# A one-core layer kernel: normalised rows kept in the residual's place, nine expert weight parts requested before the first gather, expert 0's weights freed by halves

## The chip, the cores and the metric

The kernel runs on one core of a Trainium2 chip. The metric is the device time of one execution in microseconds; before the change it is 1081.06 us, the median of 3 runs (1080.77 to 1083.02).

## The reference

One layer of a streaming encoder (an attention mixer and a gated linear mixer, merged, then a mixture of experts) over 512 prompt frames and 32 sample frames, 544 tokens of width 1024, all in float32. The part that the change touches, cut to what matters:

```python
x = x + merged @ w_out                      # residual after the mixers
h2 = rmsnorm(x, g_norm_ffn)
# hier_moe(h2): a group of 4, then 2 of its 8 experts for each token, 32 experts
out = (silu(xb @ w_gate[e]) * (xb @ w_up[e])) @ w_down[e]    # 1024 -> 512 -> 1024
y = segment_sum(out * w_buf[:, None], tok_buf)
x = x + y
return rmsnorm(x, g_norm_final)
```

The weights of the 32 experts are 6 MB each.

## The kernel before

Each engine has its own instruction list, written out by hand, and semaphores order the lists. Tokens lie in five row blocks: four of 128 and one of 32 (`NT` = 5, `ROWS`).

**Dense part.** TensorE makes all projections as split float32r products (`product`, line 1075), the last being `("wo", 7)`. SP issues the weight loads and GpSimd splits the weights. The new residual is summed transposed in `yT`, with its row sums and logits. Then `x2_rows(i)` (line 1467) turns block i back into PSUM, and ScalarE reads each block twice: `normed_row(i)` (line 2019) writes it times the inverse root mean square into `h2`, and `plain_row(i)` (line 2024) copies it into `X` (x_rows in the profile). Blocks 0 and 3 go through one pair of PSUM banks, blocks 1 and 4 through one slot of `proj` and block 2 through the other. SP stores the `h2` blocks to `token_rows` in DRAM (line 859).

**Routing.** VectorE picks two experts per token; TensorE counts ranks with products of 0/1 matrices (lines 1477 to 1484, then line 1497 for the slot maps); VectorE writes the first 128 gather indices `gidx` (line 2538). In TensorE's list `x2_rows(4)` stands behind the rank products.

**Experts.** Expert n takes 64 slots, and two experts make a pair. GpSimd gathers a pair's 128 rows from `token_rows` into `xsb` (line 962); the first gather waits for all five stored blocks and for `gidx`. TensorE turns them (line 1559), VectorE scales them into `xsT` (line 2586), and then `up` (lines 1533 and 1535) multiplies by the gate and up weights, in 8 steps, each a gate and an up product side by side, ScalarE takes silu, VectorE multiplies, TensorE turns the hidden rows, and `down` (lines 1549, 1550) follows. In a pair: up(0), turn; up(1), down(0), the transposes of the next pair's rows, turn; down(1) comes after the next up. GpSimd scatters each result to `expert_out` (line 967), and the final combination adds it to `X`.

**Weights.** Three sets of three parts (gate, up, down) of 2 MB form a ring; `load_expert(s, part, e)` (line 846) loads part `part` of expert e into set s. Where this text says (1,2) it means set 1, part 2. SP's order before: (0,0) (0,1) (0,2) (1,0) (1,1) once the merged inputs are complete; (2,0) after the last dense product; the five row stores, each once its `h2` block is there; (1,2) after all five blocks are turned; (2,1) and (2,2) after the first gather has landed (`xs_loaded`). Then expert 3's (0,0) and (0,1) after `up_done` 1, and from there `next_weights`: gate and up of the next set after the next `up_done`, the down part after `down_done`. `h2` lies over the ends of the ring, where (2,1) and (2,2) are.

Of the kernel before, what the change touches and what calls it, by code (L numbers as in the profile page):

```python
# [29 lines left out]
P = 128  # L30
# [283 lines left out]
def _build(nc, t, ctx):  # L314
# [160 lines left out]

    F_ = Region(MG)
    h2 = F_("h2", [P, NT, D])


    K_ = Region(RING)  # L480
# [11 lines left out]
    PART = 16384  # L492
    assert K_.at + PART >= HT and K_.at + 6 * PART <= YT and K_.at + 7 * PART <= MG and W_.at >= F_.at
    RT = W_.at
# [60 lines left out]
    gate_rows_done = sem("gate_rows_done")  # L555
    picks_ready = sem("picks_ready")
    half_loaded = [sem(f"half_loaded{n}") for n in range(3)]
    last_y = sem("last_y")
# [199 lines left out]
    def _(sp):  # L758
# [96 lines left out]
        sp.wait_ge(proj_done, OUT_INDEX["wo", 7] + 1)  # L855
        load_expert(2, 0, 2)
        for i in range(NT):
            sp.wait_ge(h2_ready, i + 1)
            sp.dma_start(rows[i * P:i * P + ROWS[i], :], h2[0:ROWS[i], i, :]).then_inc(rows_stored, 16)
        sp.wait_ge(x2_turned, 7 + NT)  # L860
        load_expert(1, 2, 1)

        sp.wait_ge(xs_loaded, 16)
        load_expert(2, 1, 2)
        load_expert(2, 2, 2)

# [8 lines left out]

        full, rest = divmod(NE - NSETS - 3, 2 * NSETS)
        sp.wait_ge(up_done, 1)
        for part in range(2):
            load_expert(0, part, NSETS)
        with sp.Fori(0, full) as it:  # L880
# [141 lines left out]
    def _(pe):  # L1022
# [433 lines left out]
        def x2_rows(i):  # L1456

            r = ROWS[i]
            if i in (0, 3):
                if i:  # L1460
                    pe.wait_ge(x2_copied, 1)
                out = bank[:, 0:2, :]
            else:
                _, slot = take("x2", i)
                out = proj[:, slot, :, :]
            for j in range(8):
                mm = pe.transpose(out[0:r, j // 4, (j % 4) * P:(j % 4 + 1) * P], yT[:, j, i * P:i * P + r], ident)
            mm.then_inc(x2_turned, 1)

        for i in range(4):  # L1470
            x2_rows(i)
# [13 lines left out]
        mm.then_inc(ranks_done, 1)  # L1485
        x2_rows(4)

# [29 lines left out]

        pe.wait_ge(x2_copied, NT)
        unread(2)
# [8 lines left out]

        def up(s, cols, wg, wu, done, half=None):
            for k in range(KD):  # L1530
                if half and k in (0, KD // 2):
                    half(k)
                pe.matmul(proj[0:SLOTS, s, 0, :], xsT[:, k, cols], wg[:, k * FF:(k + 1) * FF],  # L1533
                          start=(k == 0), stop=(k == KD - 1))
                mm = pe.matmul(proj[64:64 + SLOTS, s, 0, :], xsT[:, k, cols], wu[:, k * FF:(k + 1) * FF],  # L1535
                               start=(k == 0), stop=(k == KD - 1))
            mm.then_inc(done, 1)

# [28 lines left out]
        def pair(it, m):  # L1567
            pe.wait_ge(xsT_copied, it * NSETS + m + 1)
            if first_pair(it, m):
                pe.wait_ge(picks_ready, 1)  # L1570
            for s in range(2):
                u = 2 * m + s
                w = we[u % NSETS]
                for part in range(2):
                    pe.wait_ge(we_loaded[u % NSETS][part], it * 32 + 16 * (u // NSETS) + 16)
                up(s, slice(s * SLOTS, (s + 1) * SLOTS), w[0], w[1], up_done)
                if u or not first_pair(it, m):
                    go_down(it, u - 1)
                if s:
                    turn_rows(it * (16 * NSETS) + 16 * m + 32)  # L1580
                pe.wait_ge(consts_set, 1)
                pe.wait_ge(act_done[s], it * NSETS + m + 1)
                turn_hidden(s, hT2_done)
# [61 lines left out]
        def up_half(k):  # L1645
# [3 lines left out]
            for part in range(2):  # L1649
                if k:  # L1650
                    pe.wait_ge(half_loaded[part], 16)
                else:
# [36 lines left out]
    def _(act):  # L1689
# [326 lines left out]
        def normed_row(i):  # L2016
            r = ROWS[i]
            act.wait_ge(x2_turned, 7 + i + 1)
            nc.scalar.mul(h2[0:r, i, :].rearrange("p (a b) -> p a b", a=2), x2_source(i)[0:r], st_x[0:r, 4, i:i + 1])\
                .then_inc(h2_ready, 1)  # L2020

        def plain_row(i):
            r = ROWS[i]
            nc.scalar.copy(X[0:r, i, :].rearrange("p (a b) -> p a b", a=2), x2_source(i)[0:r]).then_inc(x2_copied, 1)
            if i not in (0, 3):
                act.wait_ge(x2_copied, i + 1)
                act.sem_inc(proj_read[OUT_INDEX["x2", i] % 2], 1)

        normed_row(0)
        plain_row(0)  # L2030
        normed_row(1)
        plain_row(1)
        for i in range(2, NT):
            normed_row(i)
        for i in range(2, NT):
            plain_row(i)
        for n in range(2):
            act.wait_ge(rt_exp_in, n + 1)
            v = (rG, rd)[n]
            nc.scalar.activation(v, v, ACT.Exp).then_inc(rt_exp_out, 1)  # L2040


# [39 lines left out]
    def _(dve):  # L2082
# [568 lines left out]
        def low_rows(s):  # L2651
            dve.wait_ge(last_y, s + 1)
            v.scalar_tensor_tensor(yo_lo[:, s, :], proj[:, s, 1, :], last_slots[:, s:s + 1], yo_hi[:, s, :].bitcast(F32),
                                   ALU.mult, ALU.subtract).then_inc(low_y, 1)

        def add_gated(i, c):
            r = ROWS[i]
# [70 lines left out]
```

## Time and profile before

| | |
|---|---|
| time, median of 3 runs | 1081.06 us (1080.77 to 1083.02) |
| profiled execution, its own time | 1079.51 us |
| its span, first to last instruction | 1077.7 us |
| mean granted TensorE clock | 0.966 of full |
| TensorE busy | 981.8 us (91%) |
| VectorE, ScalarE, GpSimd busy | 383.3, 286.1, 210.0 us |
| HBM read, written | 256.12 MB, 18.17 MB |

The busy times are averages over stages of different kinds, so they don't say what sets the end. What does is read from the rate of the DMA engines over the span, from the chain that ended last, from the waits of the queue that requests the weights, and from the time lines around the passage from the dense part to the experts. PE is TensorE's matmuls, PEld its weight loads, DVE VectorE, ACT ScalarE, POOL GpSimd, SP the queue engine; we is an expert weight part.

### The profile page before, as it was taken

How to read it: one execution, taken by the hardware profiler on the slowest of the kernel's cores; microseconds unless marked ns; L12 is line 12 of the kernel's file. 1: busy time of each engine (PE TensorE's matmuls, PEld its weight loads, DVE VectorE, ACT ScalarE, POOL GpSimd, SP SyncE). 2: the span in 40 equal slices, each digit the busy share in tenths (PEclk: the TensorE clock that was granted, in tenths of full speed). 3: DMA queues.
4: the chain of work that ended last, by engine and by line, in shares of the span. 5: the costliest groups of instructions: out<-in, count | busy, mean ns of one | idle time of the engine just before them, and what ended most of it. 6: DMA issues, size and time to landing. Idle time of an engine off the chain costs nothing.

```text
span 1077.7 us, 15220 instructions
## 1 busy us (share of the span) xinstructions
PE 981.8 (91%) x6267; PEld 682.0 (63%) x6267; DVE 383.3 (36%) x752; ACT 286.1 (27%) x492; POOL 210.0 (19%) x121
## 2 busy tenths in 40 slices
PE   9999999999999999999999999888788778987885
PEld 6986888889989999999995333333333333333332
DVE  7244834434787443312435122111111111111118
ACT  5435535544576621222204000000000000000012
POOL 0321222222312253433310011110110111011000
PEclk9999999999999999999999999999998999888898
DMA  9342432122121333433658999999999999999994
GB/s 222 95 92 78 132 94 60 42 77 69 51 60 30 101 87 88 157 94 98 243 241 331 411 428 426 423 426 429 427 428 426 428 428 427 426 428 428 423 415 162
DMA packets 108943, 267.56 MB, mean 248 GB/s; under 512 B 21821, under 2 KB 88797, under 8 KB 95666
## 3 DMA queue, kind: packets, MB, share of 16 engines
q1 hardware_dynamic: 104178, 258.06, 62.5%
q0 software_dynamic: 4704, 8.64, 2.1%
q8 instruction: 45, 0.74, 0.3%
q14 instruction: 16, 0.13, 0.0%
HBM read 256.12 MB, written 18.17 MB: 255 GB/s over the span
## 4 chain that ended last, share of the span: by engine, by line
PE 61%; DMA 26%; DVE 6%; ACT 3%; issue 3%; POOL 1%; SPq 0%; DVEq 0%; ACTq 0%; POOLq 0%
PE proj L1075 34%; DMA we<-in_w_exp_up 21%; PE proj L1533 12%; DMA we<-in_w_exp_down 4%; PE proj L1549 4%; PE bank L1210 2%; PE bank L1237 1%; PE bank L1223 1%; PE bank L1429 1%; DVE xsT L2586 1%; PE bank L1559 1%; PE proj L1187 1%; ACT ex L1890 1%; DVE x_rows L2666 0%; DVE hT_f L2127 0%
## 5 line engine op out<-in xcount | busy, mean ns | idle before, releaser
L1533 PE MATMUL proj<-we,xsT 128*64 128x512 f32 x512 | 249.4, 644 | 67.5 <-DMA we<-in_w_exp_up 59.8
L1535 PE MATMUL proj<-we,xsT 128*64 128x512 f32 x512 | 249.8, 645 | 0.0
L938 POOL TENSOR_TENSOR wlo<-raw,whi 128x1024 fp32r<-128x1024 f32 x68 | 156.6, 2304 | 384.5 <-PE proj L1075 360.6
L1533 PEld LDWEIGHTS proj<-we,xsT 128*64 128x64 f32 x512 | 72.9, 148 | 210.0 <-issue 198.9
L1075 PE MATMUL proj<-hT_hi,whi 128*128 128x272 f32 x688 | 147.0, 295 | 2.5 <-POOL wlo L938 1.4
L1075 PE MATMUL proj<-hT_hi,wlo 128*128 128x272 f32 x688 | 145.2, 293 | 0.0
L1075 PE MATMUL proj<-hT_lo,whi 128*128 128x272 f32 x688 | 145.0, 292 | 0.0
L2578 DVE TENSOR_TENSOR hg<-hg,proj 64x512 f32<-64x512 f32 x32 | 22.1, 690 | 307.1 <-ACT hg L2046 293.0
L2046 ACT ACTIVATE hg<-proj 64x512 f32<-64x512 f32 x30 | 17.7, 590 | 421.2 <-PE proj L1535 421.2
L1549 PE MATMUL proj<-we,hT 128*64 128x512 f32 x256 | 115.2, 593 | 1.8 <-DVE hT L2581 1.1
L1550 PE MATMUL proj<-we,hT 128*64 128x512 f32 x256 | 115.2, 593 | 0.0
L1075 PEld LDWEIGHTS proj<-hT_hi,whi 128*128 128x128 f32 x688 | 108.1, 188 | 7.4 <-issue 3.9
L1075 PEld LDWEIGHTS proj<-hT_lo,whi 128*128 128x128 f32 x688 | 108.5, 188 | 3.6 <-issue 2.8
L1075 PEld LDWEIGHTS proj<-hT_hi,wlo 128*128 128x128 f32 x688 | 108.1, 189 | 3.5 <-issue 2.5
L967 POOL DMA_INDIRECT expert_out<-yo,sidx x30 | 29.8, 994 | 385.8 <-DVE sidx L2598 375.4
L1698 ACT CAST whi<-raw 128x1024 fp32r<-128x1024 f32 x70 | 69.7, 997 | 105.2 <-PE proj L1075 97.9
L1549 PEld LDWEIGHTS proj<-we,hT 128*64 128x64 f32 x256 | 34.8, 137 | 71.0 <-issue 69.7
L1535 PEld LDWEIGHTS proj<-we,xsT 128*64 128x64 f32 x512 | 72.9, 148 | 0.0
L2595 DVE COPY yo<-proj 128x512 f32<-128x512 f32 x30 | 20.7, 692 | 66.1 <-PE proj L1550 66.1
L1550 PEld LDWEIGHTS proj<-we,hT 128*64 128x64 f32 x256 | 34.8, 137 | 0.0
L2214 DVE TENSOR_REDUCE stat<-bank 128x1 f32<-128x128 f32 (+4 forms) x40 | 19.2, 481 | 43.2 <-PE bank L1210 43.2
L2353 DVE TENSOR_TENSOR mtmp<-proj,sg 128x544 f32<-128x544 f32 x8 | 5.8, 725 | 73.1 <-PE proj L1075 73.1
(374 smaller groups left out, 1388.8 us busy)
## 6 DMA issues: line engine op xcount, KB each, us to landing
we<-in_w_exp_gate SPq DMA_DIRECT2D x31, 2048.0 KB, 32.6
we<-in_w_exp_up SPq DMA_DIRECT2D x31, 2048.0 KB, 36.9
we<-in_w_exp_down SPq DMA_DIRECT2D x31, 2048.0 KB, 39.3
raw<-in_w_in SPq DMA_DIRECT2D x43, 512.0 KB, 3.8
x_rows<-in_x_prompt SPq DMA_DIRECT2D x8, 512.0 KB, 4.8
raw<-in_w_branch_b SPq DMA_DIRECT2D x8, 512.0 KB, 4.2
raw<-in_w_out SPq DMA_DIRECT2D x8, 512.0 KB, 4.1
zc<-expert_out SPq DMA_DIRECT2D x4, 1024.0 KB, 17.8
```

The costliest lines, as they stand in the source:

```text
L938: nc.gpsimd.tensor_tensor(lo[:, 0:c], raw[n % NRAW][:, 0:c], hi[:, 0:c].bitcast(F32), ALU.subtract).then_inc(w_split, 1)
L967: pool.indirect_dma_start(out=ys[:, :], out_offset=bass.IndirectOffsetOnAxis(ap=sidx[s][:, 0:1], axis=0), in_=yo[:, s, :], in_offset=None, ...
L1075: mm = pe.matmul(proj[:, slot, half, 0:HALF], w[:, at:at + P], r[:, k, half * HALF:(half + 1) * HALF], start=(m == 0), stop=(m == len(term ...
L1210: pe.matmul(bank[0:r, u % 2, 0:n], qT[0:QK + TILES, h, q0:q0 + r], kcat[hp % 2][0:QK + TILES, a, k0:k0 + n], start=True, stop=True).then_i ...
L1533: pe.matmul(proj[0:SLOTS, s, 0, :], xsT[:, k, cols], wg[:, k * FF:(k + 1) * FF], start=(k == 0), stop=(k == KD - 1))
L1535: mm = pe.matmul(proj[64:64 + SLOTS, s, 0, :], xsT[:, k, cols], wu[:, k * FF:(k + 1) * FF], start=(k == 0), stop=(k == KD - 1))
L1549: pe.matmul(proj[0:SLOTS, s, 1, :], hT2[:, s, k, :], wd[:, k * D:k * D + FF], start=(k == 0), stop=(k == 3))
L1550: mm = pe.matmul(proj[64:64 + SLOTS, s, 1, :], hT2[:, s, k, :], wd[:, k * D + FF:(k + 1) * D], start=(k == 0), stop=(k == 3))
L1698: nc.scalar.copy(whi[n % NHIGH][:, 0:c], raw[n % NRAW][:, 0:c]).then_inc(w_high, 1)
L2214: v.tensor_reduce(stat[0:r, 1, u:u + 1], bank[0:r, u % 2, 0:n], AX.X, ALU.min).then_inc(negmax_ready, 1)
L2578: v.tensor_tensor(hg[0:SLOTS, s, :], hg[0:SLOTS, s, :], proj[64:64 + SLOTS, s, 0, :], ALU.mult).then_inc(done, 1)
L2595: v.tensor_copy(yo[:, s, :], proj[:, s, 1, :])
```

## The change

`h2` is dropped. `normed_row` writes the normalised block straight into `X`, all five blocks in order, and SP stores `X`. Once the five stores have landed, ScalarE multiplies each block of `X` by the root mean square (`plain_row`), and VectorE waits for these before it combines. (2,2) is requested with (2,0), and (2,1) with (1,2); the wait for the first gather in SP's list goes. `x2_rows(4)` moves ahead of the rank products. The two exponentials of the routing come ahead of the scaling back. Expert 3's gate and up parts are requested in halves: the first halves after a new semaphore `first_half`, which TensorE raises after step 4 of 8 of expert 0's up product, the second halves after `up_done` 1.

```diff
@@ -473,10 +473,6 @@
     mg_hi = E_("mg_hi", [P, 8, TOK], F32R)
     mg_lo = E_("mg_lo", [P, 8, TOK], F32R)
 
-    F_ = Region(MG)
-    h2 = F_("h2", [P, NT, D])
-
-
     K_ = Region(RING)
     xsb = K_("xsb", [P, D])
     xsT = K_("xsT", [P, KD, P])
@@ -490,7 +486,7 @@
     parts = [W_(f"we{n}", [P, 4096]) for n in range(3 * NSETS)]
     we = [parts[1:4], parts[4:7], [parts[0], parts[7], parts[8]]]
     PART = 16384
-    assert K_.at + PART >= HT and K_.at + 6 * PART <= YT and K_.at + 7 * PART <= MG and W_.at >= F_.at
+    assert K_.at + PART >= HT and K_.at + 6 * PART <= YT and K_.at + 8 * PART >= MG
     RT = W_.at
 
     M_ = Region(RING + 4096)
@@ -554,6 +550,7 @@
     last_gates_ready = sem("last_gates_ready")
     gate_rows_done = sem("gate_rows_done")
     picks_ready = sem("picks_ready")
+    first_half = sem("first_half")
     half_loaded = [sem(f"half_loaded{n}") for n in range(3)]
     last_y = sem("last_y")
     picked = sem("picked")
@@ -854,15 +851,13 @@
         sp.dma_start(numbers, t["token_numbers"].to_broadcast([P, TOK])).then_inc(late_loaded, 16)
         sp.wait_ge(proj_done, OUT_INDEX["wo", 7] + 1)
         load_expert(2, 0, 2)
+        load_expert(2, 2, 2)
         for i in range(NT):
             sp.wait_ge(h2_ready, i + 1)
-            sp.dma_start(rows[i * P:i * P + ROWS[i], :], h2[0:ROWS[i], i, :]).then_inc(rows_stored, 16)
+            sp.dma_start(rows[i * P:i * P + ROWS[i], :], X[0:ROWS[i], i, :]).then_inc(rows_stored, 16)
         sp.wait_ge(x2_turned, 7 + NT)
         load_expert(1, 2, 1)
-
-        sp.wait_ge(xs_loaded, 16)
         load_expert(2, 1, 2)
-        load_expert(2, 2, 2)
 
         def next_weights(it, u):
 
@@ -874,9 +869,12 @@
 
 
         full, rest = divmod(NE - NSETS - 3, 2 * NSETS)
+        sp.wait_ge(first_half, 1)
+        for part in range(2):
+            load_expert(0, part, NSETS, slice(0, 2048), half_loaded[part])
         sp.wait_ge(up_done, 1)
         for part in range(2):
-            load_expert(0, part, NSETS)
+            load_expert(0, part, NSETS, slice(2048, 4096))
         with sp.Fori(0, full) as it:
             for u in range(2 * NSETS):
                 next_weights(it, u)
@@ -1458,7 +1456,7 @@
             r = ROWS[i]
             if i in (0, 3):
                 if i:
-                    pe.wait_ge(x2_copied, 1)
+                    pe.wait_ge(h2_ready, 1)
                 out = bank[:, 0:2, :]
             else:
                 _, slot = take("x2", i)
@@ -1467,7 +1465,7 @@
                 mm = pe.transpose(out[0:r, j // 4, (j % 4) * P:(j % 4 + 1) * P], yT[:, j, i * P:i * P + r], ident)
             mm.then_inc(x2_turned, 1)
 
-        for i in range(4):
+        for i in range(NT):
             x2_rows(i)
 
 
@@ -1483,7 +1481,6 @@
             r = ROWS[i]
             mm = pe.matmul(totals, ones_b[0:r, :], picks[0:r, i, :], start=False, stop=(i == NT - 1))
         mm.then_inc(ranks_done, 1)
-        x2_rows(4)
 
 
         for _ in range(WARM):
@@ -1515,7 +1512,7 @@
             for _ in range(n):
                 pe.matmul(bank[:, 0, :], ident, cst[:, 0:512], start=True, stop=True)
 
-        pe.wait_ge(x2_copied, NT)
+        pe.wait_ge(h2_ready, NT)
         unread(2)
 
 
@@ -1526,7 +1523,7 @@
         def turned(rows_):
             return rows_[:, :].rearrange("l (p k) -> l k p", k=KD)
 
-        def up(s, cols, wg, wu, done, half=None):
+        def up(s, cols, wg, wu, done, half=None, half_done=None):
             for k in range(KD):
                 if half and k in (0, KD // 2):
                     half(k)
@@ -1534,6 +1531,8 @@
                           start=(k == 0), stop=(k == KD - 1))
                 mm = pe.matmul(proj[64:64 + SLOTS, s, 0, :], xsT[:, k, cols], wu[:, k * FF:(k + 1) * FF],
                                start=(k == 0), stop=(k == KD - 1))
+                if half_done and k == KD // 2 - 1:
+                    mm.then_inc(half_done, 1)
             mm.then_inc(done, 1)
 
         def turn_hidden(s, done):
@@ -1573,7 +1572,10 @@
                 w = we[u % NSETS]
                 for part in range(2):
                     pe.wait_ge(we_loaded[u % NSETS][part], it * 32 + 16 * (u // NSETS) + 16)
-                up(s, slice(s * SLOTS, (s + 1) * SLOTS), w[0], w[1], up_done)
+                    if isinstance(it, int) and it == 0 and u == NSETS:
+                        pe.wait_ge(half_loaded[part], 16)
+                first = s == 0 and first_pair(it, m)
+                up(s, slice(s * SLOTS, (s + 1) * SLOTS), w[0], w[1], up_done, half_done=first_half if first else None)
                 if u or not first_pair(it, m):
                     go_down(it, u - 1)
                 if s:
@@ -1648,7 +1650,7 @@
                 turn_hidden(0, hT2_done)
             for part in range(2):
                 if k:
-                    pe.wait_ge(half_loaded[part], 16)
+                    pe.wait_ge(half_loaded[part], 32)
                 else:
                     pe.wait_ge(n1[part], loads)
 
@@ -2016,28 +2018,25 @@
         def normed_row(i):
             r = ROWS[i]
             act.wait_ge(x2_turned, 7 + i + 1)
-            nc.scalar.mul(h2[0:r, i, :].rearrange("p (a b) -> p a b", a=2), x2_source(i)[0:r], st_x[0:r, 4, i:i + 1])\
+            nc.scalar.mul(X[0:r, i, :].rearrange("p (a b) -> p a b", a=2), x2_source(i)[0:r], st_x[0:r, 4, i:i + 1])\
                 .then_inc(h2_ready, 1)
+            if i not in (0, 3):
+                act.wait_ge(h2_ready, i + 1)
+                act.sem_inc(proj_read[OUT_INDEX["x2", i] % 2], 1)
 
         def plain_row(i):
             r = ROWS[i]
-            nc.scalar.copy(X[0:r, i, :].rearrange("p (a b) -> p a b", a=2), x2_source(i)[0:r]).then_inc(x2_copied, 1)
-            if i not in (0, 3):
-                act.wait_ge(x2_copied, i + 1)
-                act.sem_inc(proj_read[OUT_INDEX["x2", i] % 2], 1)
-
-        normed_row(0)
-        plain_row(0)
-        normed_row(1)
-        plain_row(1)
-        for i in range(2, NT):
+            nc.scalar.mul(X[0:r, i, :], X[0:r, i, :], st_x[0:r, 1, i:i + 1]).then_inc(x2_copied, 1)
+
+        for i in range(NT):
             normed_row(i)
-        for i in range(2, NT):
-            plain_row(i)
         for n in range(2):
             act.wait_ge(rt_exp_in, n + 1)
             v = (rG, rd)[n]
             nc.scalar.activation(v, v, ACT.Exp).then_inc(rt_exp_out, 1)
+        act.wait_ge(rows_stored, 16 * NT)
+        for i in range(NT):
+            plain_row(i)
 
 
         def pair(it, m):
@@ -2653,6 +2652,8 @@
             v.scalar_tensor_tensor(yo_lo[:, s, :], proj[:, s, 1, :], last_slots[:, s:s + 1], yo_hi[:, s, :].bitcast(F32),
                                    ALU.mult, ALU.subtract).then_inc(low_y, 1)
 
+        dve.wait_ge(x2_copied, NT)
+
         def add_gated(i, c):
             r = ROWS[i]
             dve.wait_ge(rows_loaded[i], 48)
```

## Rows read from the trace of the kernel before

**Rows 1.** Page, part 2: GB/s of the DMA engines in 40 slices.

```profile
GB/s 222 95 92 78 132 94 60 42 77 69 51 60 30 101 87 88 157 94 98 243 241 331 411 428 426 423 426 429 427 428 426 428 428 427 426 428 428 423 415 162
```

**Rows 2.** Page, part 4: the chain that ended last, by line.

```profile
PE proj L1075 34%; DMA we<-in_w_exp_up 21%; PE proj L1533 12%; DMA we<-in_w_exp_down 4%; PE proj L1549 4%; PE bank L1210 2%; PE bank L1237 1%; PE bank L1223 1%; PE bank L1429 1%; DVE xsT L2586 1%; PE bank L1559 1%; PE proj L1187 1%; ACT ex L1890 1%; DVE x_rows L2666 0%; DVE hT_f L2127 0%
```

**Rows 3.** Chain of waits in time: start us, length us, what.

```profile
691.37 36.87 DMA we<-in_w_exp_up
```

**Rows 4.** Waits of the SP queue: us in total, times, longest us.

```profile
SPq L846 <- PE proj L1535: 295.4, 28, 15.4
...
SPq L846 <- DMA xsb<-token_rows,gidx: 9.0, 1, 9.0
```

**Rows 5.** SP's timeline, 560 to 606 us: start, length, line, what.

```profile
562.81 0.33 SPq L846 DMA_DIRECT2D we<-in_w_exp_gate  x1
568.54 6.35 SPq L859 DMA_DIRECT2D token_rows<-h  x5
574.94 0.54 SPq L846 DMA_DIRECT2D we<-in_w_exp_down  x1
584.53 0.33 SPq L846 DMA_DIRECT2D we<-in_w_exp_up  x1
...
594.52 0.33 SPq L846 DMA_DIRECT2D we<-in_w_exp_gate  x1
...
605.55 0.36 SPq L846 DMA_DIRECT2D we<-in_w_exp_gate  x1
```

**Rows 6.** Stretches: length, PE, PEld, DVE, ACT, POOL, clock, DMA, GB/s.

```profile
563.00:569.00 6.00, 6.00 (x45) 5.94 (x46) 2.99 (x14) 2.54 (x5) 0.00 (x0) 0.79 0.88 339
...
563.00:605.00 42.00, 38.53 (x271) 22.32 (x273) 17.62 (x73) 14.25 (x18) 2.18 (x2) 0.92 0.89 349
...
597.00:601.00 4.00, 4.00 (x14) 1.20 (x12) 0.11 (x1) 0.00 (x0) 0.00 (x0) 0.57 1.00 406
...
605.00:609.00 4.00, 4.00 (x20) 1.28 (x17) 0.85 (x2) 0.59 (x1) 0.00 (x0) 1.00 0.96 356
...
609.00:1020.00 411.00, 346.19 (x1560) 138.12 (x1561) 71.58 (x168) 16.53 (x28) 42.44 (x42) 0.93 1.01 427
```

**Rows 7.** Timeline of the engines, 571 to 599 us.

```profile
571.57 0.24 PE L1477 MATMUL bank<-picks,before_b 128*128 128x160 bf16 x1 [0.31 <-DVE picks L2500]
...
572.32 1.05 PE L1467 MATMUL proj<-cst,yT 128*32 128x128 f32 x8
...
573.46 1.09 ACT L2019 ACTIVATE h<-proj,st_x 32x1024 f32<-32x1024 f32 x1
...
578.95 0.33 DVE L2538 TENSOR_SCALAR gidx<-bank 64x1 uint32<-64x1 f32 x2 [1.02 <-PE bank L1497]
...
580.24 1.18 POOL L962 DMA_INDIRECT xsb<-token_rows,gidx  x1 [32.02 <-DVE gidx L2538]
...
584.96 1.05 PE L1559 MATMUL bank<-cst,xsb 128*128 128x128 f32 x8
...
587.39 0.64 PE L1533 MATMUL proj<-we,xsT 128*64 128x512 f32 x1 [1.38 <-DVE xsT L2586]
...
588.40 1.00 POOL L962 DMA_INDIRECT xsb<-token_rows,gidx  x1 [6.98 <-issue]
...
598.60 1.06 PE L1533 MATMUL proj<-we,xsT 128*64 128x512 f32 x1
```

**Rows 8.** Software queue's packets and MB, 582 to 585 and 592 to 598 us.

```profile
q0 software_dynamic: 144, 0.27, 33.2%
...
q0 software_dynamic: 144, 0.25, 10.9%
```

**Rows 9.** DMA issues with us to landing; then the 30 scatters of L967.

```profile
g_fin<-in_g_norm_final SPq DMA_DIRECT2D x1, 512.0 KB, 26.8
...
token_rows<-h SPq DMA_DIRECT2D x1, 128.0 KB, 2.6
...
DMA to landing us min/median/max: 7.5/8.0/8.9
```

## The prediction

> **What bounds the kernel now.** I read the page's rate of the DMA engines first: from slice 23 to the last but one it stands at 411 to 429 GB/s, where the slices up to 20 have 30 to 243 [rows 1]. The chain that ended last says the same by lines: 34% is the dense products of line 1075, 25% is the landing of expert weights [rows 2], and in order of time the second half is a row of steps like the one at 691 us, 36.87 us of waiting for one weight part [rows 3]. So there are two stages with different limits: TensorE up to some 563 us, then the stream of the 96 weight parts of 2 MB. From 609 to 1020 us that stream moves 427 GB/s with no hole, and TensorE is busy 346 of those 411 us [rows 6]. A part costs 2.097 MB / 427 GB/s = 4.9 us, an expert 14.7 us. Whatever follows the stream (the last experts, the combination) is tied to its last byte.
>
> What matters is therefore one question: **when does the stream become continuous for good, and how many parts are still missing then?** Before that point it has holes. From 563 to 605 us it moved 349 GB/s [rows 6], that is 14.7 MB, which would take 34.3 us at 427: 7.7 us are holes. The queue of SP shows where they come from [rows 5]: one part at 562.81, the rows at 568.54 to 574.9, one part at 574.94, then 9.0 us of waiting for the first gather [rows 4], two parts at 584.53, two more at 594.52 when expert 0's up product is done, and the next at 605.55 when expert 1's is. The last two are 11 us apart, and the two parts asked for at 594.52 follow two that were asked for 10 us earlier, so at 605.55 the queue has just run out: 605 to 609 us has 356 GB/s in place of 427, a hole of 0.7 us [rows 6], and it is the last one.
>
> **What the change does to that.** It fills the holes ahead of 605 us: part (2,2) goes out with (2,0), (2,1) goes out with (1,2) without waiting for the gather, and the first halves of expert 3's two parts go out in the middle of expert 0's up product. But at the release at 605.55 the same 11 parts have been asked for, in the kernel after as before. The next request still waits for up_done 2, since set 1 isn't free earlier. The queue then is empty in both. **The end of the kernel is the moment of up_done 2 plus a constant**, and filling holes ahead of it gives nothing but the 0.7 us of the last hole, less what a queue that has run dry takes to restart: after the request at 562.81 the 6 us from 563 show 339 GB/s [rows 6], a loss of 1.2 us. At 605.55 the queue before had some 0.3 us left (four parts and a gather of 0.6 us from 585.3 on end at 605.9). Together: 1.2 - 0.7 - 0.3 = +0.2 us.
>
> So every microsecond by which expert 0 starts later is a microsecond at the end. Expert 0 starts at 587.39, after the transposes at 584.96, after the first gather, issued at 580.24, after gidx at 578.95 to 579.28 [rows 7]. The change touches this chain in these places.
>
> Gather's start. Row 4's eight transposes (1.05 us) now stand ahead of the rank products; there TensorE had a gap of 0.31 us before the product at 571.57 [rows 7], so gidx comes 0.7 us later, at 580.0. The other input is the five stored rows. SP's transfers are served in order of request: g_fin, 0.5 MB behind five parts, took 26.8 us to land, and five parts are 24.6 us [rows 9]. Part (2,2) is now ahead of the rows. The part of 562.81 has moved all but 0.07 MB by 569 (339 GB/s for 6 us [rows 6]), so (2,0) ends at 569.2, (2,2) at 574.1, and the 2.2 MB of rows at 579.3. ScalarE has the last row ready earlier than before (the two plain copies ahead of it, 1 us each, are gone; it was written at 573.46 to 574.55 [rows 7]), but that buys nothing behind this queue. A store of 128 KB takes 2.6 us to land [rows 9] and 0.3 us of it is transfer; half of the rest behind the last byte gives 580.5. GpSimd started 0.96 us after gidx was there, so the gather starts at 581.4 where it started at 580.24: **+1.2 us**. The ends are +0.7 (the rows are in time, gidx decides) and +2.4 (the whole landing time lies behind the last byte).
>
> Gather's length. Before, SP held back (2,1) and (2,2), and the gather ran almost alone: issued at 580.24, all its 144 packets were over by 585, and TensorE went on at 584.96, 4.3 us after the issue when its weight load is counted [rows 7, 8]. Now (1,2) and (2,1), 9.8 us of transfers, are queued behind the rows from 579.3 to 589.1 and it runs beside them. The trace has this case: the second gather, the same 144 packets, was issued at 588.40 beside a full queue and its packets lay in 592 to 598 us [rows 7, 8]; with the last one at 597.6, issue to landing is 9.2 us. The 30 scatters, 256 KB each, also beside a full queue, took 7.5 to 8.9 us [rows 9]. I take the second gather: 9.2 - 4.3 = **+4.9 us**. The ends are 0 (the load costs it nothing) and +6.
>
> TensorE's clock. Its warming products end at 585.1, and it now waits until some 590.6 instead of going on at once. After the two short waits around expert 0 the granted clock was at its lower level for part of 597 to 601 us (0.57 of full on average), and a matmul of 0.59 us took 1.06 us [rows 6, 7]; that stretch cost 1.7 us. It lies ahead of up_done 2. A longer wait can add one more such stretch, or put this one elsewhere: 0 to +1.7, and a gain of 1.7 if none falls there. I take **+0.8 us**.
>
> The rest is free. The five scalings back (some 1 us each) run on ScalarE between 581 and 587 us, and its next work, expert 0's silu, is due near 601; their only reader is the combination at 1050 us. If they weren't covered, silu would come late by up to 5 us, once. The exponentials move ahead, from 577.6 to some 575. Expert 3's halves: the wait on first_half stands ahead of nothing but its own loads; the two halves are 8 KB per partition instead of 16, 4 more requests of some 0.4 us in all on a queue that is idle. The five rows don't wait longer for their slots: row 4 needs the slot of row 1, which ScalarE leaves before row 3 is turned.
>
> **Sum** against the profiled execution, 1079.51 us: +0.2 +1.2 +4.9 +0.8 = +7.1, that is 1086.6. The median of the runs before is 1081.06, 1.55 above the profiled one; with the same distance, 1088.2. I forecast **1088**. Its own range is +3 to +11 on the median, 1084 to 1092.
>
> **Rivals.**
>
> First: the gather doesn't mind the queue. Then only +1.2 + 0.2 is left and the clock's part falls, 1081.06 + 1.4 = 1082.5: no change that can be measured. For it speaks that the first gather's packets take only a few per cent of the engines' time. Against it stand the second gather and 30 scatters. The Trainium skill, "DMA: Bandwidth & Descriptors", section "Anatomy of one DMA — SWDGE (gpsimd) path", has a fit of this kind, a fixed 2.0 us plus the bytes at 436 GB/s with nothing in it for what else is queued; as an estimate by that page this gather would take 2.6 us in both kernels. The trace disagrees as soon as the queue is full (9.2 us for the same bytes).
>
> Second, on the other side: the holes are worth something. If up_done 2 weren't what the stream waits for, all 7.7 us of holes would be won: 1073.4. For that expert 1's up product would have to be over at 598, and expert 0 started only at 587.39; two products of 7 us and the 2 us between them don't fit. A small gain is possible in another way: gather undisturbed and the slow stretch at 597 to 601 gone, 1.4 - 1.7 - 0.7 = -1.0 us, and with a gather issued on time some 1078.5.
>
> Third, worse: the gather lands as late as the bounds allow (+2.4 and +6) and a second slow stretch falls into the up products (+1.7): +10.3, 1091.4.
>
> Fourth: the change doesn't do what it says, since the requests of SP stay behind its waits for the five rows. (1,2) and (2,1) can't go before row 4's store, at some 574, and then the queue is full anyway; this is part of the forecast.
>
> **How the numbers follow.** A measurement of this kernel can tell about 0.2%, 2.2 us, from no change; its bounds are 1078.9 and 1083.2. Forecast 0.70, first rival 0.14, second 0.08, third 0.08. The forecast's low end adds 0.01 to no change. That gives faster 0.08, same 0.15, slower 0.77. The range takes in the first rival and most of the third: 1082 to 1092.
>
> **What would show it.** In the profile after: the stream without a hole from 563 to near 590 us, then a hole until the middle of expert 0's up product, and a second one of 3 to 5 us ahead of the request that follows up_done 2; the rows landing near 580.5; the first gather's packets spread over 5 us beside full loads and TensorE's first transposes of the gathered rows near 590.6 instead of 584.96; expert 0's product near 593.5; the request after up_done 2 near 612; then 427 GB/s to the end. I'm wrong if the first transposes stay near 586 (then the contention was mis-sized), or if the request near 612 comes while the queue still holds loads (then the stream, not expert 1, decides, and the change gains).

## The result and the profile after

The changed kernel takes 1090.23 us (median of 5 runs, 1087.81 to 1091.49) beside 1081.06 us before: ratio 1.0082, 95% interval 1.0064 to 1.010. It is slower by 9.2 us; 1088 was forecast, in a range of 1082 to 1092. The profiled execution took 1090.23 us over a span of 1088.4 us. That span is 10.7 us longer than the one of before, but 1.5 us of it lies ahead of all that was changed: the request of (2,0), the last event that both kernels share, comes at 564.29 instead of 562.81 us [rows 5]. So where two traces are compared below, times are counted from that request in each.

The page's rate of the DMA engines in the 40 slices, and the chain by line, of the kernel after:

```profile
GB/s 217 97 91 78 128 96 59 47 71 68 60 49 31 107 84 92 169 82 85 300 244 313 288 428 426 426 425 428 428 426 427 425 428 428 426 426 428 426 415 163
...
DMA we<-in_w_exp_up 20%; PE proj L1530 12%; DMA we<-in_w_exp_down 4%; PE proj L1548 3%; DMA xsb<-token_rows,gidx 1%; PE bank L1558 1%; DVE xsT L2585 1%; SPq L843 1%; DVE x_rows L2667 0%; DVE x_rows L2660 0%; PE proj L1532 0%; DVEq L310 0%; PE bank L1541 0%; DVE yo_lo L2652 0%; DVE zc L2678 0%
```

Slice 23, in which the stream stood at 411 GB/s before, now has 288 [rows 1]. The stream is still what ends last, and a new member has joined the chain: the first gather (xsb<-token_rows). The SP queue's timeline and its longest wait, after:

```profile
564.29 0.33 SPq L843 DMA_DIRECT2D we<-in_w_exp_gate  x1
564.67 0.43 SPq L843 DMA_DIRECT2D we<-in_w_exp_down  x1
570.30 5.42 SPq L857 DMA_DIRECT2D token_rows<-x_rows  x5
575.76 0.55 SPq L843 DMA_DIRECT2D we<-in_w_exp_down  x1
576.36 0.70 SPq L843 DMA_DIRECT2D we<-in_w_exp_up  x1
603.58 0.33 SPq L843 DMA_DIRECT2D we<-in_w_exp_gate  x1
...
607.01 0.33 SPq L843 DMA_DIRECT2D we<-in_w_exp_gate  x1
...
616.35 0.36 SPq L843 DMA_DIRECT2D we<-in_w_exp_gate  x1
```

```profile
SPq L843 <- PE proj L1532: 313.9, 29, 26.5
```

All nine parts are asked for by 577.1 us, as the change intends. Then SP has nothing that it may ask for until 603.58, 26.5 us, the longest of the 29 waits for the up product; the kernel before asked for parts at 584.53 and 594.52 in that time [rows 5]. The request after up_done 2, at 605.55 before, is at 616.35.

The engines between the request of (2,0) and that request (start us, length us, engine, line, what; in brackets the idle time before and what ended it), the landing of the first gather, the stretches (columns as in [rows 6]), and the packets of the software queue, which carries the gathers, in 586 to 589, 589 to 592 and 592 to 595 us (packets, MB, share), all of the kernel after:

```profile
583.66 5.30 ACT L2029 ACTIVATE x_rows<-x_rows,st_x 128x1024 f32<-128x1024 f32 x5 [6.57 <-DMA token_rows<-x_rows]
...
584.52 1.19 POOL L960 DMA_INDIRECT xsb<-token_rows,gidx  x1 [34.82 <-DMA token_rows<-x_rows]
...
594.65 1.97 PE L1558 MATMUL bank<-cst,xsb 128*128 128x128 f32 x8 [6.01 <-DMA xsb<-token_rows,gidx]
...
598.00 1.11 PE L1530 MATMUL proj<-we,xsT 128*64 128x512 f32 x1 [1.38 <-DVE xsT L2585]
```

```profile
DMA to landing us min/median/max: 10.1/10.1/10.1
```

```profile
575.00:577.00 2.00, 2.00 (x6) 0.89 (x5) 1.81 (x6) 1.89 (x4) 0.00 (x0) 1.00 0.66 201
...
592.00:595.00 3.00, 0.35 (x2) 0.35 (x3) 0.00 (x0) 0.00 (x0) 0.00 (x0) 0.50 0.21 81
...
595.00:600.00 5.00, 3.62 (x14) 1.98 (x14) 1.49 (x4) 0.00 (x0) 0.98 (x1) 0.50 0.00 0
...
615.00:620.00 5.00, 5.00 (x26) 1.77 (x23) 1.05 (x2) 0.59 (x1) 0.00 (x0) 1.00 0.60 203
620.00:1020.00 400.00, 340.80 (x1519) 132.07 (x1517) 70.76 (x167) 15.97 (x27) 42.55 (x42) 0.92 1.01 427
```

```profile
q0 software_dynamic: 2, 0.01, 0.7%
...
q0 software_dynamic: 60, 0.23, 19.0%
...
q0 software_dynamic: 82, 0.03, 3.7%
```

The gather now waits for the stored rows (ScalarE's first scaling back, at 583.66, is released by the same stores as POOL), it lands 10.1 us after its issue, its 144 packets are spread from 588.5 to 594 us, TensorE idles 6.01 us for it, and the queue is empty from 595 to 600 us and nearly so around the request after up_done 2 at 616.35 (203 GB/s in 615 to 620 us). From 620 us on the stream moves 427 GB/s, as before.

### The profile page after: what moved, and what is told of

Its sections match the earlier page's. It is cut to its first block and busy times, and to the rows that moved or that the text cites. A ratio compares the mean times of both kernels' runs of the same rounds, so it can differ in the third digit from the quotient of the medians.

```text
span 1088.4 us, 15224 instructions
## 1 busy us (share of the span) xinstructions
PE 990.4 (91%) x6267; PEld 682.0 (63%) x6267; DVE 383.3 (35%) x752; ACT 287.3 (26%) x492; POOL 210.3 (19%) x121
## 5 line engine op out<-in xcount | busy, mean ns | idle before, releaser
L1530 PE MATMUL proj<-we,xsT 128*64 128x512 f32 x512 | 255.2, 657 | 61.9 <-DMA we<-in_w_exp_up 50.9
L1532 PE MATMUL proj<-we,xsT 128*64 128x512 f32 x512 | 255.5, 657 | 0.0
L1530 PEld LDWEIGHTS proj<-we,xsT 128*64 128x64 f32 x512 | 74.4, 151 | 211.1 <-issue 198.0
L2045 ACT ACTIVATE hg<-proj 64x512 f32<-64x512 f32 x30 | 17.7, 592 | 422.4 <-PE proj L1532 422.4
L1532 PEld LDWEIGHTS proj<-we,xsT 128*64 128x64 f32 x512 | 74.4, 151 | 0.0
```

The source lines that it names most:

```text
L2045: nc.scalar.activation(hg[0:SLOTS, s, :], proj[0:SLOTS, s, 0, :], ACT.Silu).then_inc(silu_done, 1)
```

## The experiments

Two theories. **Mine:** the end is the request after up_done 2 plus a constant, and that request comes late because weight parts stand ahead of the stored rows and beside the gather. **The rival:** the loss comes from what else the change does: rows normalised in place, row 4 turned earlier, halves. The table holds the readings of all profiled executions. t0 is the request of (2,0); "end" is the span; all but the last two columns are differences of two starts in one trace.

| kernel | gather issued - t0 | transposes of its rows - issue | request after up_done 2 - transposes | that request - t0 | end - that request | ratio to before, 95% interval |
|---|---|---|---|---|---|---|
| before | 17.4 | 4.7 | 20.6 | 42.7 | 472.2 | 1 |
| after | 20.2 | 10.1 | 21.7 | 52.1 | 472.0 | 1.0082 (1.0064 to 1.0100) |
| SP's order of before | 17.8 | 6.3 | 18.9 | 43.0 | 472.3 | 1.0000 (0.999 to 1.001) |
| (2,1) held | 20.3 | 5.5 | 19.0 | 44.7 | 473.6 | 1.0032 (1.0019 to 1.0044) |
| (2,2) behind the rows | 17.8 | 10.9 | 23.9 | 52.6 | 472.2 | 1.0096 (1.0078 to 1.0113) |
| before + halves | 17.4 | 4.7 | 20.6 | 42.7 | 472.1 | 0.9998 (0.9988 to 1.0007) |
| after, no halves | 20.3 | 10.3 | 21.3 | 51.9 | 474.6 | 1.0095 (1.0081 to 1.0110) |
| after + expert 4 by halves | 20.4 | 10.1 | 21.5 | 52.0 | 469.6 | 1.0060 (1.0043 to 1.0077) |
| after + 6 warming products | 20.8 | 10.3 | 19.0 | 50.1 | 471.9 | 1.0060 (1.0037 to 1.0084) |
| (2,2) behind the rows + 4 warming | 17.8 | 11.3 | 23.7 | 52.8 | 472.0 | 1.0053 (1.0031 to 1.0075) |
| before, gather alone | 17.4 | 4.7 | 20.6 | 42.7 | 476.5 | 1.0040 (1.0025 to 1.0055) |
| mixed version | 17.6 | 6.1 | 18.9 | 42.6 | 471.7 | 0.9980 (0.9970 to 0.9991) |

(In the versions with expert 4 by halves, the request after up_done 2 is that of the second halves.)

The second column is not always the landing. In the kernel before, in "before + halves" and in "gather alone", TensorE was still in its warming products when the rows landed (4.2 to 4.5 us after the issue), and took them up 0.2 to 0.5 us later; in "SP's order of before" 2 us later. Where TensorE waited for the rows, as in the kernel after, the column is the landing.

**Experiment 1, e3_sp_order_before: the change with SP's old request order.**

```diff
         load_expert(2, 0, 2)
-        load_expert(2, 2, 2)
...
         load_expert(1, 2, 1)
+        sp.wait_ge(xs_loaded, 16)
         load_expert(2, 1, 2)
+        load_expert(2, 2, 2)
```

> The changed kernel with SP's request order of the kernel before: (2,2) and (2,1) both wait for the first gather again; in-place normalisation, late scaling back, row 4 turned ahead of the rank products and the halves of expert 3 are kept. My theory (the end is the request after up_done 2 plus a constant, and the loss came from weight parts in the gather's way): the gather starts on gidx, 0.4 us later than before, and runs almost alone; 0 to +1 us on the kernel before, ratio 1.000 to 1.001. Rival (the loss comes from the in-place rows, the turned order or the halves): it stays near +9 us, ratio 1.008.

1081.63 us, ratio 1.000 (0.999 to 1.001). SP's requests, and GpSimd and TensorE:

```profile
585.75 0.33 SPq L843 DMA_DIRECT2D we<-in_w_exp_up  x1
...
606.59 0.36 SPq L843 DMA_DIRECT2D we<-in_w_exp_gate  x1
```

```profile
581.04 3.37 PE L1514 MATMUL bank<-cst 128*128 128x512 f32 x4
...
581.38 1.19 POOL L961 DMA_INDIRECT xsb<-token_rows,gidx  x1 [32.41 <-DVE gidx L2538]
...
587.70 1.05 PE L1559 MATMUL bank<-cst,xsb 128*128 128x128 f32 x8
```

The whole loss is gone with all else of the change in place: the rival falls. The gather is issued 0.4 us later than in the kernel before, as gidx decides again, and has landed at 585.75, 4.4 us after its issue, as in the kernel before. TensorE takes up its rows 2 us later than it could: a stretch at the lower clock now lies in the warming products (3.37 us for the four records, 1.98 us before), and none falls into the two up products (18.9 against 20.6 us). That the early turn of row 4 moved it there is not tested by itself.

**Experiment 2, e1_hold_21: only (2,1) waits for the gather.**

```diff
         load_expert(1, 2, 1)
+        sp.wait_ge(xs_loaded, 16)
         load_expert(2, 1, 2)
```

> The changed kernel, only (2,1) waits for the first gather again. Theory: the rows still land late behind (2,2) (gather issued 2.8 us later than before), and (1,2), 4.9 us of transfers, is the only part beside the gather, so it is slowed for some half of its time: +4 to +6 us on the kernel before, ratio 1.004 to 1.0055. Rival (the gather isn't slowed by the part behind (1,2)): as the changed kernel, +9. If the stream's holes were worth something it would be slower than the changed kernel, over +9.

1083.87 us, ratio 1.0032 (1.0019 to 1.0044), some 3.5 us over the kernel before. The one wait is worth more than half of the loss:

```profile
583.38 1.19 POOL L961 DMA_INDIRECT xsb<-token_rows,gidx  x1 [34.86 <-DMA token_rows<-x_rows]
...
588.83 1.16 PE L1559 MATMUL bank<-cst,xsb 128*128 128x128 f32 x8 [1.36 <-DMA xsb<-token_rows,gidx]
```

The gather is issued 2.8 us late as in the changed kernel, but has its rows at TensorE after 5.45 us instead of 10.13. The total is half a microsecond under the low end of what was expected, for no stretch at the lower clock falls into the up products. From the request to the end it has 1.4 us more than the kernel before; this isn't explained, and the queue held no loads at that request (160 GB/s in the 2 us after it).

**Experiment 3, e2_22_behind_rows: (2,2) behind the stores, still ahead of the gather.**

```diff
         load_expert(2, 0, 2)
-        load_expert(2, 2, 2)
...
         load_expert(2, 1, 2)
+        load_expert(2, 2, 2)
```

> The changed kernel, (2,2) requested behind the five row stores and (1,2), (2,1), still ahead of the gather. Theory: the rows land before gidx, so the gather is issued 2.4 us earlier than in the changed kernel, but it still runs beside a full queue: +6 to +7.5 us on the kernel before, ratio 1.006 to 1.007. Rival (only the store delay matters): +0.5 us. Rival (the order of the stores doesn't matter since the gather waits for other things): +9.

1091.3 us, ratio 1.0096 (1.0078 to 1.0113): not the 1.006 to 1.007 that I expected. GpSimd and TensorE, and the stretches of that kernel:

```profile
582.01 1.18 POOL L960 DMA_INDIRECT xsb<-token_rows,gidx  x1 [32.39 <-DVE gidx L2537]
...
592.94 1.97 PE L1558 MATMUL bank<-cst,xsb 128*128 128x128 f32 x8 [4.48 <-DMA xsb<-token_rows,gidx]
```

```profile
593.00:602.00 9.00, 7.62 (x24) 3.28 (x26) 1.49 (x4) 0.00 (x0) 1.00 (x1) 0.55 0.12 35
608.00:612.00 4.00, 4.00 (x12) 1.20 (x14) 0.41 (x1) 0.00 (x0) 0.00 (x0) 0.57 1.02 424
```

The first half came as expected: gidx decides again and the gather is issued 2.4 us earlier. But it takes 0.8 us more (three parts stand beside it; that they are the cause is not tested by itself), and TensorE has two stretches at the lower clock ahead of up_done 2, one during the transposes and expert 0's product (0.55 of full) and one in expert 1's (0.57): 23.9 us from the transposes to the request. -2.4 + 0.8 + 2.2 = +0.6 us, which is what the trace shows (52.6 against 52.1).

**Experiment 4, e8_warm: warming products while TensorE waits.** In the changed kernel:

```diff
-        unread(2)
+        unread(8)
         turn_rows(16)
```

> The changed kernel with six more of the warming products (their result is read by nobody) ahead of the transposes of the first gathered rows, so that TensorE is busy for some 5 of the 6 us for which it waits for the first gather. Theory: the lower clock during the transposes and expert 0's up product (0.9 and 1.7 us in the changed kernel) goes, and up_done 2 and the end come 1 to 2.6 us earlier: ratio to the kernel before 1.0055 to 1.0075. Rival (the clock has no part in the loss, or the slow stretch only moves into expert 1's product): no change, 1.008 to 1.009.

1087.61 us, ratio 1.0060 (1.0037 to 1.0084). TensorE, and the same stretch of its clock:

```profile
584.61 7.13 PE L1513 MATMUL bank<-cst 128*128 128x512 f32 x16
593.31 1.17 PE L1558 MATMUL bank<-cst,xsb 128*128 128x128 f32 x8 [1.56 <-DMA xsb<-token_rows,gidx]
```

```profile
594.00:602.00 8.00, 6.62 (x35) 2.43 (x35) 1.49 (x4) 0.00 (x0) 1.00 (x1) 1.00 0.30 71
```

With TensorE busy to 591.7 us its granted clock is full (1.00) over the transposes and expert 0's product, the transposes take 1.17 instead of 1.97 us, and the way to the request after up_done 2 is 19.0 instead of 21.7 us. The two ratios' intervals overlap, so the runs alone don't separate it from the changed kernel. The trace shows the clock's part in one execution, at 1086.08 us the fastest of its six.

**Experiment 5, e9_warm_rows_first: experiment 3 with four more warming products.** The same edit, `unread(6)`, on the kernel of experiment 3.

> The kernel with (2,2) requested behind the row stores, and four more warming products ahead of the same transposes. Without them its gather was issued 2.4 us earlier than the changed kernel's, took 0.8 us more, and TensorE had two stretches at the lower clock ahead of up_done 2. Theory (the store delay is real and was hidden by the clock): both stretches go, up_done 2 comes 3 to 5 us earlier, +4.5 to +7 us on the kernel before, ratio 1.004 to 1.0065, and 1 to 2 us below the changed kernel with its own warming products. Rival (the order of the stores is worth nothing): equal to that one.

1086.95 us, ratio 1.0053 (1.0031 to 1.0075), inside what was expected of the runs. Its profiled execution lies at the upper end of them: 1089.75 us, where they go from 1084.36 to 1089.94. TensorE's clock in it:

```profile
594.00:601.00 7.00, 6.22 (x16) 1.88 (x18) 0.93 (x4) 0.00 (x0) 1.00 (x1) 0.51 0.13 36
607.00:611.00 4.00, 4.00 (x13) 1.28 (x14) 0.42 (x1) 0.00 (x0) 0.00 (x0) 0.58 1.01 424
```

Both stretches at the lower clock are there all the same, though TensorE now waited only 1.3 us for the gather, so the filling isn't reliable; the spread of the runs (5.6 us) fits that. Against experiment 4 (1.0060) nothing is told apart: what the order of the stores alone is worth at the end of the kernel stays open. Only that it issues the gather 2.4 to 3 us earlier is shown: at 17.8 us in both kernels that have it, at 20.2 to 20.8 in those with (2,2) ahead of the rows.

**Experiment 6, e4_halves_only: the halves on the kernel before.** SP's edit (on TensorE, the semaphore and the wait of the change):

```diff
-        sp.wait_ge(up_done, 1)
+        sp.wait_ge(first_half, 1)
         for part in range(2):
-            load_expert(0, part, NSETS)
+            load_expert(0, part, NSETS, slice(0, 2048), half_loaded[part])
+        sp.wait_ge(up_done, 1)
+        for part in range(2):
+            load_expert(0, part, NSETS, slice(2048, 4096))
```

> The kernel before with one part of the change: the gate and up parts of expert 3 requested by halves, the first halves in the middle of expert 0's up product. Theory: the next request still waits for up_done 2, so nothing moves: -0.7 to +0.5 us. Rival (filling the stream earlier is worth its time): up to -3.5 us, ratio 0.997, the time by which the first halves go out earlier.

1080.7 us, ratio 0.9998 (0.9988 to 1.0007). SP's requests:

```profile
590.23 0.33 SPq L847 DMA_DIRECT2D we<-in_w_exp_gate  x1
...
593.66 0.33 SPq L847 DMA_DIRECT2D we<-in_w_exp_gate  x1
...
604.69 0.36 SPq L847 DMA_DIRECT2D we<-in_w_exp_gate  x1
```

The first halves go out 28.3 us after t0, where the whole parts went out after 31.7. The request after up_done 2 is where it was, 42.7, and so is the end. Loads asked for 3.4 us earlier are worth nothing here.

**Experiment 7, e5_no_halves: the change without the halves.** The same edit, reversed, on the kernel after.

> The changed kernel without the halves: expert 3's gate and up parts whole, after up_done 1. Theory: the queue is empty when they are asked for at up_done 1 and they take 9.8 us and the restart, which ends 1 to 2 us after up_done 2, so the last hole closes and the end is later by about that: 0 to +2 us on the changed kernel, ratio to the kernel before 1.008 to 1.010. Rival (halves are the part that costs): below the changed kernel, ratio under 1.007.

1091.74 us, ratio 1.0095 (1.0081 to 1.0110). SP's requests:

```profile
605.73 0.33 SPq L843 DMA_DIRECT2D we<-in_w_exp_gate  x1
...
615.07 0.36 SPq L843 DMA_DIRECT2D we<-in_w_exp_gate  x1
```

The parts of expert 3, 4.2 MB or 9.8 us of transfers, are asked for 9.3 us ahead of the request at 615.07 on a queue that is empty, so the queue still holds them then: end minus request is 474.6 in place of 472.0. In the changed kernel, then, the halves earn 2.6 us by these two traces; the intervals of the two ratios overlap (1.0095 and 1.0082). They pay only where the rest of the change has emptied the queue: on the kernel before they earned nothing (experiment 6).

**Experiment 8, e6_gate_moved: the change, and expert 4 by halves too.** Nothing on TensorE's path moves, only the point that the stream waits for:

```diff
+        sp.wait_ge(first_half, 2)
+        for part in range(2):
+            load_expert(1, part, 1 + NSETS, slice(0, 2048), fourth_loaded[part])
+        sp.wait_ge(up_done, 2)
+        for part in range(2):
+            load_expert(1, part, 1 + NSETS, slice(2048, 4096))
```

> The changed kernel, with expert 4's gate and up parts by halves as well: the first halves after step 4 of expert 1's up product, 3.5 us ahead of up_done 2. This moves the point that the stream waits for and nothing on TensorE's path. Theory: the hole ahead of the request after up_done 2 (the stretch 615 to 620 us has 203 GB/s in the changed kernel, 2.6 us of hole) closes: -2 to -3 us on the changed kernel, ratio to the kernel before 1.0055 to 1.0065. Rival (the end hangs on the gather and TensorE alone): no change, 1.008.

1087.54 us, ratio 1.0060 (1.0043 to 1.0077). SP, and the stretches:

```profile
611.84 0.33 SPq L844 DMA_DIRECT2D we<-in_w_exp_gate  x1
...
615.27 0.33 SPq L844 DMA_DIRECT2D we<-in_w_exp_gate  x1
```

```profile
610.00:615.00 5.00, 5.00 (x26) 1.63 (x24) 0.00 (x0) 0.00 (x0) 0.00 (x0) 1.00 1.01 423
615.00:620.00 5.00, 5.00 (x29) 2.29 (x25) 1.65 (x4) 0.59 (x1) 0.00 (x0) 1.00 1.00 411
```

The hole of 615 to 620 us (203 GB/s after) is closed: 411. The end comes 2.4 us nearer to up_done 2 while TensorE is as late as before (52.0). So it was the stream, and nothing of TensorE's own, that waited at that point. The ratio is where the theory put it (1.0055 to 1.0065), but its interval overlaps that of the changed kernel, so this rests on the traces.

**Experiment 9, e10_gather_alone: the kernel before with (1,2) behind the gather.**

```diff
-        load_expert(1, 2, 1)
-
         sp.wait_ge(xs_loaded, 16)
+        load_expert(1, 2, 1)
```

> The kernel before, with (1,2) also waiting for the first gather, so that nothing at all runs beside the gather and the hole in the stream is 4.9 us longer. Theory: the gather gains at most 1 us, and now the queue still holds loads when up_done 2 comes, so the stream and not up_done 2 decides: +2.5 to +4 us, ratio 1.0023 to 1.0037. Rival (only the gather and TensorE decide, holes never count): -1 to 0 us.

1085.28 us, ratio 1.0040 (1.0025 to 1.0055), at and a little over the high end of what was expected. SP, and the stretches:

```profile
586.51 0.33 SPq L846 DMA_DIRECT2D we<-in_w_exp_down  x1
...
607.60 0.36 SPq L846 DMA_DIRECT2D we<-in_w_exp_gate  x1
```

```profile
578.00:588.00 10.00, 9.74 (x119) 6.12 (x117) 6.30 (x23) 4.36 (x6) 1.19 (x1) 1.00 0.23 55
588.00:607.00 19.00, 16.11 (x69) 5.51 (x70) 2.61 (x6) 0.59 (x1) 1.00 (x1) 0.91 0.98 416
```

The gather alone takes 4.2 us to land (582.30 to 586.51), no less than in the kernel before (4.3), where the tail of (1,2) ran until the gather's first packets. The request after up_done 2 is at 42.7 as before, and the end is 4.3 us later: now the queue isn't empty at that request, and a hole counts. So the kernel before stands where both limits meet: delay the gather and the one counts, delay the loads and the other does.

**Experiment 10, e7_best: a version from what was learnt.** In-place rows; the first half of (2,2) with (2,0), its second half and (2,1) behind the gather; row 4 turned after the rank products; experts 3 and 4 by halves.

```diff
         load_expert(2, 0, 2)
-        load_expert(2, 2, 2)
+        load_expert(2, 2, 2, slice(0, 2048), half_loaded[2])
...
         load_expert(1, 2, 1)
+        sp.wait_ge(xs_loaded, 16)
         load_expert(2, 1, 2)
+        load_expert(2, 2, 2, slice(2048, 4096))
```

> A version meant to beat both: in-place rows and late scaling back kept; with (2,0) only the first half of (2,2) goes ahead of the row stores (2.5 us of transfers, which the queue has free before the rows); (2,1) and the second half of (2,2) wait for the gather; row 4 is turned behind the rank products as before; experts 3 and 4 by halves. Theory: the gather starts and runs as before, the stream is 2.4 us ahead and no longer waits for up_done 2, and the last hole of 0.7 us closes: -2 to -3.5 us on the kernel before, ratio 0.9968 to 0.998. Rival (the stream's lead is lost to another wait): no change.

1079.21 us, ratio 0.9980 (0.9970 to 0.9991): faster than the kernel before by 0.2%, and than the changed one by 1%. Its timeline of GpSimd and TensorE, and its stretches:

```profile
581.96 1.18 POOL L973 DMA_INDIRECT xsb<-token_rows,gidx  x1 [32.23 <-DMA token_rows<-x_rows]
...
588.10 1.16 PE L1572 MATMUL bank<-cst,xsb 128*128 128x128 f32 x8 [1.48 <-DMA xsb<-token_rows,gidx]
```

```profile
589.00:603.00 14.00, 11.11 (x55) 4.01 (x55) 2.60 (x6) 0.59 (x1) 1.00 (x1) 1.00 1.00 405
603.00:611.00 8.00, 8.00 (x42) 2.90 (x39) 1.30 (x3) 0.59 (x1) 0.00 (x0) 1.00 1.01 420
```

The gather is issued at 17.6 us. It lands later than in the kernel before (6.1 against 4.3 us); (1,2), pushed back by the half part, then still ran. But the stream has a lead, and it doesn't run dry at up_done 2 (420 GB/s over it). Of the 0.2% the two traces show only a part: from t0 to the end 514.3 us, where the kernel before has 514.9. Which of the pieces earns it was not separated.

## Why the prediction was right, and where it was not

**The frame held.** "The end of the kernel is the moment of up_done 2 plus a constant": before, after and five of the variants have 471.9 to 472.3 us from that request to the end, while the request itself moves by 10 us. The mixed version has 471.7. Where the queue still held loads at the request (no halves, gather alone) the constant is larger, 474.6 and 476.5, and where it was moved ahead (expert 4 by halves) it is smaller, 469.6. The 473.6 of "(2,1) held" doesn't fit and is open, so a difference of a microsecond or so in this constant should not be read as the stream's.

**The terms.** Forecast and measured, from the differences of the table's first two lines:

| term | forecast | bounds | measured |
|---|---|---|---|
| start of the gather | +1.2 | +0.7 to +2.4 | +2.8 |
| length of the gather, up to the transposes | +4.9 | 0 to +6 | +5.4 |
| TensorE's clock | +0.8 | 0 to +1.7 | +1.1 |
| from the request to the end | +0.2 | | -0.1 |
| sum | +7.1 | | +9.2 |

**The step that failed** is the gather's start; it came out above its own upper bound. I had the mechanism (the rows are served behind (2,2), and the gather waits for them instead of for gidx) but not the size. The rows were expected in at 17.7 us after t0; the first scaling back, released by their landing, is at 19.4. 1.1 us of these 1.7 lies where the queue passes from the two weight parts to the rows: 575 to 577 us moved 201 GB/s where I had counted 427. The same dip stands in the traces of experiments 4, 7 and 8 (197, 205 and 195 GB/s for 2 us); why the rate falls there is open. The other 0.6 us I haven't placed. The other input of the gather, gidx, is 0.4 us later than in the kernel before (580.82 and 578.95 us in their traces, of which 1.5 us lie ahead of t0), not 0.7, and decides nothing here.

**Length of the gather.** The second gather of the kernel before was the right row to read, and still short: 9.2 us were forecast from issue to landing, 10.1 were measured, against 4.3 before. That is +5.8, of which TensorE feels 5.4, since before it was still busy for 0.4 us when the rows were in. The Trainium skill, "DMA: Bandwidth & Descriptors", section "Anatomy of one DMA — SWDGE (gpsimd) path", gives such a transfer a fixed part of some 2.0 us and its bytes at 436 GB/s; as an estimate by that page this gather takes 2.6 us in every kernel. The traces contradict it: 4.2 us alone and 10.1 beside a full queue for the same 144 packets.

How the queue slows it can be read from the packets. From 589 to 592 us the weight parts run beside the gather and 60 of its packets pass, 20 per us, or one each 0.8 us on each of 16 engines. A 16 KB packet of a weight part takes 16 KB at 427/16 GB/s, 0.6 us, and the gather's own 4 KB 0.15 us more: an estimate of one weight packet for each packet of the gather. The Trainium skill, the same page, section "Queues, rings and completion order", says that a DMA engine takes turns between the queues that have work, packet by packet. The trace agrees as long as weight parts are there. From 592 us on they have run out (81 GB/s in 592 to 595 us), and the other 82 packets, nearly all small (0.03 MB), pass quickly. In experiment 3, where three parts last as long as the gather does, its packets in 586 to 592.5 us are

```profile
q0 software_dynamic: 144, 0.27, 10.8%
```

that is 9 for each engine, 0.7 us each. So the length of the gather also depends on how many loads stand beside it.

**The clock.** The sum came out near (+1.1 for +0.8), in part by luck, as it is a difference of larger terms. The transposes take 1.97 instead of 1.05 us, +0.9; expert 0's product is 1.9 us longer; and the stretch of 1.7 us that the kernel before has in expert 1's product is gone. The prediction had named that it may lie elsewhere, but its +0.8 was a middle between bounds. Two versions with the same instructions on TensorE, experiments 1 and 3, differ by 5 us in this term alone (18.9 and 23.9). What decides where such a stretch falls wasn't found.

**The last term.** The +0.2 from the request to the end came near the measured -0.1, but one of its parts doesn't follow from its own figures: four parts of 4.9 us and a gather of 0.6 from 585.3 on end at 605.5, not 605.9, so the queue would have had nothing left at 605.55, and the term would be +0.5. And the hole ahead of the request after up_done 2, for which 3 to 5 us were forecast, is there but short, some 1.3 us: the halves are asked for at 603.58 and 607.01, and the stream still moves 401 GB/s from 614 to 615 us, and 66 from 615 to 616.

**What was free was free.** The five scalings back took 5.3 us beside the gather, the halves and the in-place rows cost nothing (experiments 1 and 6).

**The rivals.** That the gather doesn't mind the queue fell with the 10.1 us. The measured 1090.23 us lies nearer to the third rival's 1091.4 than to the forecast of 1088: the two gather terms came out above and near their upper bounds, and only the second slow stretch stayed away. The range held because it took in most of that rival. That holes are worth something fell with experiment 6 for the kernel as it is, and came back where the queue isn't empty at the request (7 and 9).

## What to carry to other kernels

Before filling a hole in a stream, ask whether the buffer whose release ends the next hole comes any earlier; if not, the filled hole only moves. Keep small transfers that an engine waits for ahead of, not behind or beside, long ones that nobody needs yet: here parts of 2 MB that no product needed for another 30 us more than doubled the time that a 0.27 MB gather took to land. To gain from early requests, move the release as well, and let the small transfer pass: that version is 1% faster than the one that only asked early.

## What was not expected of the hardware

Where one queue passed from loads with 16 KB rows to stores with 4 KB rows, 1.1 us of transfer time was lost (201 GB/s for 2 us). A small gather beside a full queue of 16 KB packets took 10.1 us in place of 4.3. Holding back the last part ahead of it as well gave the gather nothing (4.2 and 4.3 us). And two kernels with the same instructions on TensorE, which differ only in what SP asks for when, are 5 us apart through its clock: by the time from the transposes to the request after up_done 2, four of the kernels (18.9 to 19.0 us) have no stretch at the lower level there, six have one, and the two with three parts beside the gather have two.
